# A PEER layer on one core: dense gates scattered into DRAM by accumulating indirect stores instead of built from one-hot products

## The chip, the cores and the metric

One Trainium2 chip, one NeuronCore of it, float32 throughout. The metric is device time in microseconds (us) from the first to the last instruction of the program, the median of several runs. The engines are TensorE (PE in the profile; PEld is its weight load), the vector engine (DVE), ScalarE (ACT), GpSimd (POOL) and SyncE (SP), each with its own instruction stream; they meet at semaphores. A name with a q behind it (SPq) is the queue side of an engine, on which it issues DMAs. All DMAs run on 16 DMA engines.

## What is computed

```python
BATCH, SEQ, D_MODEL = 1, 1024, 1024
SB_HEADS, SB_HEAD_DIM, Q_BLOCK = 8, 64, 128
PEER_HEADS, PEER_N_KEYS, PEER_TOPK = 8, 128, 16       # 128^2 single-neuron experts

h = layer_norm(x, ln0_g, ln0_b)
mix = concat(pool_mixer(h @ w_in[:, :512]), stick_breaking_attention(q, k, v)) @ w_out
h = layer_norm(DN_ALPHA * h + mix, ln1_g, ln1_b)
h = layer_norm(DN_ALPHA * h + peer(h), ln2_g, ln2_b)

def peer(x, w_query, sub_keys, u_table, v_table):
    q = (xt @ w_query).reshape(T, PEER_HEADS, 2, PEER_HALF_DIM)
    scores = jnp.einsum('thpc,pnc->thpn', q, sub_keys)
    top_s, top_i = lax.top_k(scores, PEER_TOPK)
    cand_s = top_s[:, :, 0, :, None] + top_s[:, :, 1, None, :]
    cand_i = top_i[:, :, 0, :, None] * PEER_N_KEYS + top_i[:, :, 1, None, :]
    best_s, best_pos = lax.top_k(cand_s, PEER_TOPK)
    expert_idx = jnp.take_along_axis(cand_i, best_pos, axis=-1)
    gate = jax.nn.softmax(best_s, axis=-1)
    # per token, over its 8 heads x 16 picks:
    act = jax.nn.gelu(einsum('td,thkd->thk', x, u_table[idx])) * gate
    out = einsum('thk,thkd->td', act, v_table[idx])
```

Each of the 1024 tokens picks 8 x 16 = 128 of 16,384 experts, an expert being one row of `u_table` and one of `v_table`. Two heads of a token can pick the same expert; its gates then add up.

## The kernel before

The tokens are 8 blocks of 128. The program is written out by hand: each engine has one stream, and the order within a stream is the order in the code. In time it goes through these stages.

- Normalization, the projection through `w_in` in chunks, the value projection, pooling.
- Attention in blocks of 128 queries (on TensorE the loop over b, from L846 on), each followed by the output projection with `w_out` (L855), which SP loads once at L379, as soon as the value projection is done; before the loop over blocks TensorE waits for it. `x1`, the normalized result, goes to DRAM.
- Query projection and scores, and on the vector engine the head loop `head`, over the 8 heads: two top-16 searches (`top16`), the candidate sums, a top-16 over 50 candidates, and then the lookup of the expert number. For the lookup L1172 compares each of the 128 picks of a partition (8 blocks of 16) with the 50 candidate places (128x6400), GpSimd multiplies that by the candidates' expert numbers (L492) and folds it twice (L496, L500), and `finish_head`, which runs one head later, sums what is left (L1133) and normalizes the gates (L1138 to L1140). L1175 and L1176 subtract the largest score ahead of the exponential on ScalarE (L661).
- The gate matrix of the dense half. The first 4 blocks of tokens (`GATHERED`) get their experts by gathers; for the other 4 (`DENSE`) all 16,384 experts are computed, and each expert's result is multiplied by the token's gate or zero. Their gates, a matrix of 16,384 experts by 512 tokens, 33.5 MB, are built in this stage: for each token the picks are on the partitions, the vector engine makes one-hot rows of both halves of the expert number (L1200, in `hot_batch`), GpSimd multiplies one of them by the gates (L506), TensorE multiplies the two for every token (L942), ScalarE copies the result out (L685), and SP stores it to `gates_scratch` (L399) block by block.
- The last stage, 32 groups of 4 tiles of 128 experts. Dense half: TensorE multiplies a u tile by the tokens (L956), ScalarE applies gelu (L724), the vector engine multiplies by the gate tile (L1250), TensorE multiplies by the v tile (L967), the vector engine adds the result to the sum (L1256). Gathered half, in the same 32 steps (units): GpSimd gathers 16 rows of u (L527) and 16 of v (L532) for each partition's token, and the vector engine takes the dot products (L1233) and adds the weighted rows (L1241). u tiles and gate tiles are loaded from ScalarE's queue (L702, L705), v tiles from SP's.
- The last normalization and the store of the output.

`idx_all` holds all expert numbers, `gate_all` all gates, 8 blocks x 128 picks for each partition. A `Steps` link is an instruction that counts up a semaphore and a wait for it.

Of the kernel before, what the change touches and what calls it, by code (L numbers as in the profile page):

```python
# [20 lines left out]
F32 = mybir.dt.float32  # L21
# [6 lines left out]
P = 128  # L28
# [26 lines left out]
BATCH = 8  # L55
HOT_RING = 4
BATCHES = DT // BATCH
BLOCK_BATCHES = P // BATCH
KEY_HALF = N_KEYS // 2
# [47 lines left out]
def layer_kernel(nc, x, ln0_g, ln0_b, w_in_chunks, w_v, pool_w, pool_b, pool_scale, w_out,  # L107
# [4 lines left out]
    g_dram = nc.dram_tensor("gates_scratch", (TILES, P, DT), F32).ap()  # L112
# [4 lines left out]
    with ctx:  # L117
# [10 lines left out]
        def region(kib, cols):  # L128
# [12 lines left out]
        pick_cols = region(48, 3 * DT).rearrange("p (r t) -> p r t", r=3)  # L141
        pick_rows = region(72.5, 3 * DT).rearrange("p (r t) -> p r t", r=3)

        key1_hot = hT[:, :, 0:DT].rearrange("p (s c) (t n) -> p s c t n", s=HOT_RING, n=N_KEYS)
        key2_hot = region(176, HOT_RING * BATCH * P).rearrange("p (s c t n) -> p s c t n", s=HOT_RING, c=BATCH // 4, t=4)

        gates = [[region(kib, KEY_HALF * P).rearrange("p (n t) -> p n t", n=KEY_HALF) for kib in slot]
                 for slot in ((32, 80), (112, 144))]
# [27 lines left out]
        match = [region(kib, BLOCKS * TOPK * CANDS).rearrange("p (g c) -> p g c", c=CANDS) for kib in (168, 80)]  # L176
# [16 lines left out]
        head_cols = small("head_cols", [P, TOPK])  # L193
        iota_k = small("iota_k", [P, N_KEYS])
# [13 lines left out]
        cand_e = [region(kib, BLOCKS * CANDS).rearrange("p (b k) -> p b k", b=BLOCKS) for kib in (105, 107)]  # L208
# [82 lines left out]
        picks_split = sem("picks_split")  # L291
        picks_turned = sem("picks_turned")
        picks_kept = sem("picks_kept")
        key1_gated = sem("key1_hot_gated")
        key1_ready = sem("key1_hot_ready")
        key2_ready = sem("key2_hot_ready")
        gates_done = sem("gates_done")
        gates_copied = sem("gates_copied")
        gates_stored = [sem(f"gates_stored{i}") for i in range(2)]
        match_ready = sem("match_ready")  # L300
        match_weighed = sem("match_weighed")
        match_folded = sem("match_folded")
# [42 lines left out]
        def per_token(r, t):  # L345

            return pick_rows[:, r, bass.ds(t * BATCH, BATCH)].rearrange("p (c t) -> p c t", t=4).unsqueeze(3).broadcast_to([P, BATCH // 4, 4, N_KEYS])


        @block.sync  # L350
        def _(sync):
# [44 lines left out]
            for b in range(DENSE):  # L396
                sync.wait_ge(gates_copied, BLOCK_BATCHES * (b + 1))
                for kh in range(2):
                    sync.dma_start(g_dram[kh * KEY_HALF:(kh + 1) * KEY_HALF, :, cols(b)].rearrange("n p t -> p n t"),  # L399
                                   gates[b % 2][kh]).then_inc(gates_stored[b % 2], 16)  # L400
                if b == DENSE - 2:

                    sync.wait_ge(gates_stored[0], 16 * DENSE)
                    sync.wait_ge(x1_stored, 16 * BLOCKS)
                    sync.dma_start(x1_all, x1_dram.rearrange("b p d -> p b d")).then_inc(x1_back, 16)
# [953 lines left out]
```

## Time and profile before

| | |
|---|---|
| median of 3 runs | 3280.87 us (3280.03 to 3287.15) |
| span of the profiled execution | 3281.7 us |
| PE busy | 2830.4 us, 86% |
| DVE busy | 2354.2 us, 72% |
| POOL busy | 1583.2 us, 48% |
| ACT busy | 454.2 us, 14% |
| moved by DMA | 788.61 MB, mean 240 GB/s |

The profile is of one execution; its span is that of the instructions, and its length is the profiled execution's own time for what follows. Busy shares are means over stages that differ. In the groups, a row gives the line of the kernel, engine, operation, what it writes and reads, the count, then busy us in all and mean ns of one, and behind the last bar the engine's idle time ahead of it with what ended it. [...]

### The profile page before, as it was taken

To read this page: it belongs to the slowest core of one execution; us is meant where nothing else is said; L and a number is where in the kernel's file an instruction comes from. 1 tells how busy PE (TensorE), PEld (TensorE's weight loads), DVE (VectorE), ACT (ScalarE), POOL (GpSimd) and SP (SyncE) were. 2 spreads that over 40 slices of the span, in tenths; PEclk is the share of its full clock that TensorE was granted. 3 is DMA by queue.
4 is the path that set the end of the run, shared out by engine and by line. 5 is a ranking of instruction groups with operands and counts; after the bars stand their busy time and mean duration, and the time that the engine had idled before them with its cause. 6 is when DMAs were issued, how large, how long until landed. Compare 5 with 4: busy or idle time off the path is not lost.

```text
span 3281.7 us, 30807 instructions
## 1 busy us (share of the span) xinstructions
PE 2830.4 (86%) x8284; PEld 1426.2 (43%) x8284; DVE 2354.2 (72%) x4247; ACT 454.2 (14%) x767; POOL 1583.2 (48%) x1248
## 2 busy tenths in 40 slices
PE   5999999999574246638999999999999999999996
PEld 3445556654232135533444444444444444444442
DVE  4202323228999989946888888888889888898878
ACT  1102445530000012220000000000000000010000
POOL 0000222312525266645666666666666666666663
PEclk9998999999787668878999999999999999999998
DMA  4101000000000003569999999999999999999995
GB/s 171 64 26 71 26 13 26 13 13 33 19 20 0 0 0 102 161 211 384 407 406 404 402 401 390 408 408 398 392 408 398 408 403 397 395 399 409 402 404 222
DMA packets 281808, 788.61 MB, mean 240 GB/s; under 512 B 22672, under 2 KB 88976, under 8 KB 281744
## 3 DMA queue, kind: packets, MB, share of 16 engines
q0 software_dynamic: 148608, 541.13, 41.9%
q1 hardware_dynamic: 93568, 141.56, 12.2%
q10 hardware_dynamic: 39568, 105.27, 8.3%
q14 instruction: 50, 0.41, 0.0%
q8 instruction: 14, 0.23, 0.0%
HBM read 741.74 MB, written 46.14 MB: 240 GB/s over the span
## 4 chain that ended last, share of the span: by engine, by line
PE 68%; issue 16%; DVE 6%; POOL 5%; DMA 2%; ACT 2%; DVEq 0%; ACTq 0%; POOLq 0%; SPq 0%
PE bank L967 27%; PE bank L956 26%; PE bank L769 5%; DVE arena L1200 4%; POOL arena L492 3%; PE bank L855 3%; PE bank L817 2%; PE bank L794 2%; POOL arena L496 1%; DMA arena<-in_peer_u,idx_u 1%; PE bank L834 1%; PE bank L824 1%; DMA gates_scratch<-arena 1%; PE bank L827 1%; ACT arena L600 1%
## 5 line engine op out<-in xcount | busy, mean ns | idle before, releaser
L956 PE MATMUL bank<-arena 128*128 128x512 f32 x2048 | 904.0, 595 | 39.8 <-DMA arena<-in_u_tiles 39.8
L967 PE MATMUL bank<-arena 128*128 128x512 f32 x2048 | 902.3, 594 | 5.9 <-DVE arena L1250 5.9
L527 POOL DMA_INDIRECT arena<-in_peer_u,idx_u x512 | 561.2, 1096 | 510.6 <-DVE arena L1233 358.3
L1233 DVE SCALAR_TENSOR_TENSOR arena<-arena 128x1024 f32<-128x1024 f32 x512 | 624.0, 1223 | 161.3 <-DMA arena<-in_peer_u,idx_u 137.9
L1241 DVE SCALAR_TENSOR_TENSOR arena<-arena,act_g 128x1024 f32 (+1 forms) x512 | 658.8, 1287 | 8.9 <-DVE act_g L1225 8.0
L532 POOL DMA_INDIRECT arena<-in_peer_v,idx_v x512 | 565.8, 1105 | 166.2 <-issue 145.1
L956 PEld LDWEIGHTS bank<-arena 128*128 128x128 f32 x2048 | 390.6, 191 | 532.6 <-issue 491.5
L967 PEld LDWEIGHTS bank<-arena 128*128 128x128 f32 x2048 | 390.2, 191 | 498.0 <-issue 491.0
L724 ACT ACTIVATE arena<-bank 128x512 f32<-128x512 f32 x128 | 76.4, 597 | 1541.2 <-PE bank L956 1540.8
L1256 DVE TENSOR_TENSOR arena<-arena,bank 128x512 f32<-128x512 f32 x256 | 170.7, 678 | 133.4 <-PE bank L967 133.3
L1200 DVE TENSOR_TENSOR arena<-iota_k,arena 128x1024 f32<-128x1024 f32 x128 | 252.5, 2049 | 3.5 <-ACT arena L677 3.5
L492 POOL TENSOR_TENSOR arena<-arena 128x6400 f32<-128x6400 f32 x8 | 100.4, 12553 | 315.5 <-DVE arena L1172 315.5
L942 PE MATMUL bank<-arena 128*128 128x128 f32 x1024 | 158.3, 318 | 99.1 <-POOL arena L506 96.4
L899 PE MATMUL bank<-arena 128*128 128x512 f32 x512 | 225.0, 597 | 1.1 <-ACT arena L623 1.1
L506 POOL TENSOR_TENSOR arena<-arena 128x1024 f32<-128x1024 f32 x64 | 173.0, 2703 | 91.0 <-DVE arena L1200 91.0
L942 PEld LDWEIGHTS bank<-arena 128*128 128x128 f32 x1024 | 144.1, 225 | 113.4 <-ACT arena L685 74.6
L476 POOL TENSOR_TENSOR arena<-arena 128x512 f32<-128x512 f32 x56 | 71.0, 1269 | 199.0 <-PE bank L824 101.9
L769 PE MATMUL bank<-arena 128*128 128x512 f32 x384 | 166.6, 595 | 0.0
L1077 DVE SCALAR_TENSOR_TENSOR arena<-bank,arena 128x512 f32<-128x512 f32 x72 | 49.7, 690 | 161.8 <-ACT arena L602 161.8
L899 PEld LDWEIGHTS bank<-arena 128*128 128x128 f32 x512 | 97.4, 193 | 117.5 <-issue 116.2
L921 PE MATMUL bank<-keys_sb,arena 128*128 128x128 f32 x256 | 42.5, 334 | 112.5 <-DVE arena L1151 101.3
L1056 DVE TENSOR_SCALAR arena<-bank,pool_bs 128x1024 f32<-128x1024 f32 x4 | 5.4, 1344 | 160.8 <-PE bank L801 160.8
(133 smaller groups left out, 2185.6 us busy)
## 6 DMA issues: line engine op xcount, KB each, us to landing
arena<-in_u_tiles ACTq DMA_DIRECT2D x128, 512.0 KB, 6.8
arena<-in_peer_v SPq DMA_DIRECT2D x32, 2048.0 KB, 15.5
gates_scratch<-arena SPq DMA_DIRECT2D x8, 4096.0 KB, 22.9
arena<-gates_scratch ACTq DMA_DIRECT2D x128, 256.0 KB, 8.2
arena<-in_wq_chunks SPq DMA_DIRECT2D x16, 512.0 KB, 3.3
arena<-in_peer_u,idx_u POOLq DMA_INDIRECT x512, 9.6
arena<-in_peer_v,idx_v POOLq DMA_INDIRECT x512, 9.8
arena<-in_x SPq DMA_DIRECT2D x8, 512.0 KB, 4.1
```

Of the source, the lines that this page charges most:

```text
L492: pool.tensor_tensor(match4, match4, cand_e[par].unsqueeze(2).broadcast_to([P, BLOCKS, TOPK, CANDS]), ALU.mult).then_inc(match_folded, 1)
L506: pool.tensor_tensor(key1_hot[:, par], key1_hot[:, par], per_token(2, t), ALU.mult).then_inc(key1_gated, 1)
L527: pool.indirect_dma_start(u_ring[:, k % U_RING, :], None, peer_u, bass.IndirectOffsetOnAxis(ap=idx_u[:, u_par, k:k + 1], axis=0)).then_inc ...
L532: pool.indirect_dma_start(v_ring[:, k % V_RING, :], None, peer_v, bass.IndirectOffsetOnAxis(ap=idx_v[:, v_par, k:k + 1], axis=0)).then_inc ...
L769: mm = pe.matmul(bank[:, 4 * half + s, :], w_ring[:, s, c, :], hT[:, c, cols(half, HALF)], start=(c == 0), stop=(c == DCH - 1))
L899: mm = pe.matmul(bank[:, 2 * (s % 2) + half, :], w_ring[:, s, c, :], hT[:, c, cols(half, HALF)], start=(c == 0), stop=(c == DCH - 1))
L942: mm = pe.matmul(bank[:, 2 * slot + t // 4, cols(t % 4)], key2_hot[:, slot, t // 4, t % 4, :], key1_hot[:, slot, t // 4, t % 4, :], start= ...
L956: mm = pe.matmul(bank[:, q % 2, :], ut_ring[:, q % 2, c, :], hT[:, c, DT:SEQ], start=(c == 0), stop=(c == DCH - 1))
L967: mm = pe.matmul(bank[:, 2 + o % OUT_RING, :], act_ring[:, s, cols(o // 2)], vt_ring[:, s, cols(o % 2, HALF)], start=(q == 0), stop=(q == ...
L1200: dve.tensor_tensor(hot[:, par], iota_k[:].unsqueeze(1).unsqueeze(1).broadcast_to([P, BATCH // 4, 4, N_KEYS]), per_token(r, t), ALU.is_equ ...
L1233: dve.scalar_tensor_tensor(row, row, 1.0, of_block(x1_all, b), ALU.mult, ALU.mult, accum_out=hid[:, par, k:k + 1]).then_inc(u_free, 1)
L1241: dve.scalar_tensor_tensor(of_block(res, b), v_ring[:, s, :], act_g[:, par, k:k + 1], of_block(res, b), ALU.mult, ALU.add).then_inc(v_free, 1)
```

## The change

The one-hot stage is taken out on all engines. In its place the gate matrix lies in four DRAM tensors, one for each dense block, `gates_scratch0` to `3`, each of 16,384 x 128 single elements. SP fills them with zeros early, from a region that GpSimd clears at the start; the region is a part of the one that `w_out` is later loaded into, so that load waits for the zeros to have landed. After each head GpSimd issues 4 x 16 indirect stores that add: a store takes one pick of one head and block, a gate for each of the 128 tokens (partitions), and adds it to the element `expert * 128 + token`. The four parts have a semaphore each, and a head's stores to a part wait for those of the head before. GpSimd then goes on to the gathers. The multiply and the whole sum of the lookup move to the vector engine, and a head is finished within itself, not one head later. ScalarE and SP load the first u tiles and v tiles once the heads are through, and the gate tiles and the last normalization's rows after all stores have landed. A gate tile is loaded by four DMAs.

```diff
+        zeros = region(96, ZERO_COLS)
...
+            sync.wait_ge(zeros_made, 1)
+            for part in g_parts:
+                rows = part.rearrange("(z p c) o -> z p (c o)", p=P, c=ZERO_COLS)
+                for n in range(ZEROINGS):
+                    sync.dma_start(rows[n], zeros).then_inc(gates_zeroed, 16)
             sync.wait_ge(v_done, BLOCKS)
+            sync.wait_ge(gates_zeroed, 16 * DENSE * ZEROINGS)
             sync.dma_start(wo, w_out.rearrange("(c p) d -> p c d", p=P)).then_inc(wo_loaded, 16)
...
-            for par in range(2):
-                sync.wait_ge(gates_stored[par], 16 * DENSE)
-            load_ln(ln2_g, ln2_b, ln2_rows)
+            sync.wait_ge(x1_stored, 16 * BLOCKS)
+            sync.dma_start(x1_all, x1_dram.rearrange("b p d -> p b d")).then_inc(x1_back, 16)
+            sync.wait_ge(head_picked, PEER_HEADS)
...
             load_v_group(0, 0)
             load_v_group(1, 1)
+            for d in range(DENSE):
+                sync.wait_ge(gate_added[d], 16 * PICKS)
+            load_ln(ln2_g, ln2_b, ln2_rows)
...
-            with pool.Fori(0, PEER_HEADS // 2) as i:
-                for par in range(2):
-                    pool.wait_ge(match_ready, 2 * i + par + 1)
...
-            def gate_batch(t, par):
...
+            def scatter_head(h):
+
+                pool.wait_ge(head_picked, h + 1)
+                for d in range(DENSE):
+                    need(pool, gate_added[d], 16 * TOPK * h)
+                    for k in range(TOPK):
+                        m = d * PICKS + h * TOPK + k
+                        pool.indirect_dma_start(g_parts[d], bass.IndirectOffsetOnAxis(ap=place_all[:, m:m + 1], axis=0),
+                                                gate_all[:, GATHERED * PICKS + m:GATHERED * PICKS + m + 1], None,
+                                                compute_op=ALU.add).then_inc(gate_added[d], 16)
+
+            pool.wait_ge(gates_zeroed, 16 * DENSE * ZEROINGS)
+            for h in range(PEER_HEADS):
+                scatter_head(h)
+
             pool.wait_ge(res_init, BLOCKS)
...
             def load_gate_tile(j, s):
-                act.dma_start(g_ring[:, s, :], g_dram[bass.ds(j, 1)].rearrange("o p t -> p (o t)")).then_inc(gt_loaded[s], 16)
-
+                for d in range(DENSE):
+                    act.dma_start(g_ring[:, s, cols(d)], g_tiles[d][bass.ds(j, 1)].rearrange("o p t -> p (o t)")).then_inc(gt_loaded[s], 16)
+
+            g_tiles = [part.rearrange("(j p t) o -> j p (t o)", j=TILES, p=P) for part in g_parts]
             for j in range(2):
                 load_u_tile(j, j)
+            for d in range(DENSE):
+                act.wait_ge(gate_added[d], 16 * PICKS)
+            for j in range(2):
                 load_gate_tile(j, j)
...
             def finish_head(h, par):
 
-                dve.wait_ge(match_weighed, h + 1)
-                steps.link(dve.tensor_reduce(expert_f, match[par][:, :, 0:FOLDED], AX.X, ALU.add))
+                match4 = match.rearrange("p (b k) c -> p b k c", k=TOPK)
+                steps.link(dve.tensor_tensor(match4, match4, cand_e.unsqueeze(2).broadcast_to([P, BLOCKS, TOPK, CANDS]), ALU.mult))
+                steps.link(dve.tensor_reduce(expert_f, match, AX.X, ALU.add))
...
+                dve.tensor_scalar(place_h, experts[:, GATHERED:], float(P), token_of[:], ALU.mult, ALU.add)
...
-                if not first:
-                    finish_head(h - 1, 1 - par)
-                flat_p = best_pf.rearrange("p b k -> p (b k)")
-                dve.tensor_tensor(match[par], iota_k[:, 0:CANDS].unsqueeze(1).broadcast_to([P, BLOCKS * TOPK, CANDS]),
-                                  flat_p.unsqueeze(2).broadcast_to([P, BLOCKS * TOPK, CANDS]), ALU.is_equal).then_inc(match_ready, 1)
-
...
+                flat_p = best_pf.rearrange("p b k -> p (b k)")
+                steps.link(dve.tensor_tensor(match, iota_k[:, 0:CANDS].unsqueeze(1).broadcast_to([P, BLOCKS * TOPK, CANDS]),
+                                             flat_p.unsqueeze(2).broadcast_to([P, BLOCKS * TOPK, CANDS]), ALU.is_equal))
+                finish_head(h, par)
```

SP's queue of the kernel before, from the first query weights (`in_wq_chunks`) to the first block of the attention stage:

```order
L377 DMA arena<-in_wq_chunks 128x1024 x4
L379 DMA arena<-in_w_out 128x8x1024
L385 DMA arena<-h_scratch 128x1024
L387 DMA x_scratch<-arena 128x1024
L86 UNCONDITIONAL_BRANCH
```

The same place of the changed kernel:

```order
L357 DMA arena<-in_wq_chunks 128x1024 x4
L362 DMA gates_scratch<-arena 128x4096 x16
L365 DMA arena<-in_w_out 128x8x1024
L371 DMA arena<-h_scratch 128x1024
L373 DMA x_scratch<-arena 128x1024
L83 UNCONDITIONAL_BRANCH
```

Sixteen stores of zeros have come between the query weights and `w_out`.

The vector engine of the kernel before, at the end of the second head; L1133 to L1140 finish the first head, L1172 to L1176 belong to the second:

```order
L1127 MAX_INDEX arena<-arena 128x8 x8
L1168 CAST arena<-arena 128x128
L1133 TENSOR_REDUCE arena<-arena 128x128
L1136 CAST arena<-arena 128x8x16
L1138 TENSOR_REDUCE gate_sum<-arena 128x8
L1139 RECIPROCAL gate_sum<-gate_sum 128x8
L1140 TENSOR_TENSOR arena<-arena,gate_sum 128x8x16
L1172 TENSOR_TENSOR arena<-iota_k,arena 128x6400
L1175 COPY gate_sum<-arena 128x8
L1176 TENSOR_TENSOR arena<-arena,gate_sum 128x128
```

The end of a head on the vector engine of the changed kernel:

```order
L1060 MAX_INDEX arena<-arena 128x8 x8
L1107 CAST arena<-arena 128x128
L1108 COPY gate_sum<-arena 128x8
L1109 TENSOR_TENSOR arena<-arena,gate_sum 128x128
L1111 TENSOR_TENSOR arena<-iota_k,arena 128x6400
L1066 TENSOR_TENSOR arena<-arena 128x6400
L1067 TENSOR_REDUCE arena<-arena 128x128
L1072 CAST arena<-arena 128x8x16
L1073 TENSOR_SCALAR arena<-arena,token_of 128x4x16
L1075 TENSOR_REDUCE gate_sum<-arena 128x8
L1076 RECIPROCAL gate_sum<-gate_sum 128x8
L1077 TENSOR_TENSOR arena<-arena,gate_sum 128x8x16
```

The match (L1111) stands behind the subtraction now, and the multiply (L1066) and the sum of all 6400 elements (L1067) follow it, and all of it is of the same head.

GpSimd of the kernel before, one head of its loop over the lookup, behind which the loop over L506 follows:

```order
L492 TENSOR_TENSOR arena<-arena 128x6400
L495 ISA
L496 TENSOR_TENSOR arena<-arena 128x128x25
L498 REGISTER_ALU
L500 TENSOR_TENSOR arena<-arena 128x128x12
```

GpSimd of the changed kernel, all that stands between its attention loop (L461) and the gathers (L494, L499):

```order
L461 REGISTER_ALU
L461 COMPARE_AND_BRANCH
L475 DMA gates_scratch<-arena 2097152x1 x512
L494 DMA arena<-in_peer_u,idx_u 128x1024 x17
L499 DMA arena<-in_peer_v,idx_v 128x1024
```

Its multiplies and folds are gone, and 512 stores stand ahead of the first gather.

## Rows read from the trace of the kernel before

**Rows 1.** Windows by stage: busy us per engine, clock, DMA share, GB/s.

```profile
213.00:294.00 81.00, 74.48 (x185) 36.31 (x186) 8.15 (x8) 12.77 (x22) 3.13 (x6) 0.92 0.17 65
...
700.00:1171.00 471.00, 273.47 (x794) 139.22 (x792) 412.31 (x1749) 20.03 (x27) 170.69 (x24) 0.80 0.04 15
1171.00:1471.00 300.00, 161.15 (x1036) 146.55 (x1036) 257.63 (x139) 78.81 (x139) 175.24 (x65) 0.80 0.43 126
...
1525.00:3252.00 1727.00, 1726.58 (x4016) 763.80 (x4016) 1468.82 (x2005) 105.03 (x179) 1106.38 (x1005) 1.00 1.01 399
```

**Rows 2.** Groups of instructions, 700 to 1171 us (the head loop).

```profile
L492 POOL TENSOR_TENSOR arena<-arena 128x6400 f32<-128x6400 f32 x8 | 100.4, 12553 | 315.5 <-DVE arena L1172 315.5
L1176 DVE TENSOR_TENSOR arena<-arena,gate_sum 128x128 f32<-128x128 f32 x8 | 100.4, 12552 | 1.2
...
L1172 DVE TENSOR_TENSOR arena<-iota_k,arena 128x6400 f32<-128x6400 f32 x8 | 54.6, 6825 | 1.2
...
L1133 DVE TENSOR_REDUCE arena<-arena 128x128 f32<-128x1664 f32 x7 | 13.2, 1886 | 1.0
...
L1138 DVE TENSOR_REDUCE gate_sum<-arena 128x8 f32<-128x128 f32 x7 | 2.0, 279 | 0.0
```

**Rows 3.** L1172: shortest, median, longest ns; first and last start.

```profile
L1172 DVE TENSOR_TENSOR arena<-iota_k,arena x8: 6824/6824/6826, 764.6 to 1144.6; 128x6400 f32<-128x6400 f32 x8
```

**Rows 4.** Timeline of SP's queue, 205 to 320 us.

```profile
212.63 0.34 SPq L377 DMA_DIRECT2D arena<-in_wq_chunks  x1
269.36 0.40 SPq L379 DMA_DIRECT2D arena<-in_w_out  x1
```

**Rows 5.** DMA, 271 to 281 us, where only `w_out` moves.

```profile
DMA packets 986, 4.04 MB, mean 404 GB/s; under 512 B 0, under 2 KB 0, under 8 KB 986
...
q1 hardware_dynamic: 986, 4.04, 100.5%
```

**Rows 6.** DMA issues of the whole run: KB, median us to landing.

```profile
arena<-in_peer_u,idx_u POOLq DMA_INDIRECT x512, 9.6
...
arena<-in_w_out SPq DMA_DIRECT2D x1, 4096.0 KB, 12.9
```

**Rows 7.** The chain that ended last, 205 to 320 us: start, us.

```profile
293.78 1.11 PE bank L846 x4
```

**Rows 8.** DMA, 1264 to 1290 us: stores of the gates alone.

```profile
q1 hardware_dynamic: 9951, 5.08, 68.6%
```

**Rows 9.** Timeline of GpSimd, 1470 to 1478 us: start, us, [idle before].

```profile
1472.24 1.05 POOL L527 DMA_INDIRECT arena<-in_peer_u,idx_u  x1 [35.04 <-DMA gates_scratch<-arena]
1473.59 0.96 POOL L527 DMA_INDIRECT arena<-in_peer_u,idx_u  x1 [0.30 <-issue]
1474.86 0.94 POOL L527 DMA_INDIRECT arena<-in_peer_u,idx_u  x1 [0.30 <-issue]
```

**Rows 10.** Timeline of GpSimd, 1800 to 1810 us.

```profile
1805.29 0.94 POOL L527 DMA_INDIRECT arena<-in_peer_u,idx_u  x1 [0.30 <-issue]
1806.54 1.41 POOL L532 DMA_INDIRECT arena<-in_peer_v,idx_v  x1 [0.30 <-issue]
```

**Rows 11.** Timeline of the vector engine, 1800 to 1810 us.

```profile
1805.91 1.22 DVE L1233 SCALAR_TENSOR_TENSOR arena<-arena 128x1024 f32<-128x1024 f32 x1 [1.86 <-DMA arena<-in_peer_u,idx_u]
```

**Rows 12.** The chain, 1440 to 1540 us (the last stage fills).

```profile
1476.11 17.73 DMA arena<-in_peer_u,idx_u
...
1495.93 11.57 DMA arena<-in_peer_u,idx_u
...
1524.72 10.20 PE bank L967 x16
```

**Rows 13.** DMA, 3000 to 3050 us.

```profile
DMA packets 5849, 20.42 MB, mean 408 GB/s; under 512 B 608, under 2 KB 608, under 8 KB 5849
```

**Rows 14.** The page, costliest groups: busy us, mean ns, idle before.

```profile
L527 POOL DMA_INDIRECT arena<-in_peer_u,idx_u x512 | 561.2, 1096 | 510.6 <-DVE arena L1233 358.3
...
L724 ACT ACTIVATE arena<-bank 128x512 f32<-128x512 f32 x128 | 76.4, 597 | 1541.2 <-PE bank L956 1540.8
```

More of the change, by code:

```diff
@@ L111, in layer_kernel @@
     h0_dram = nc.dram_tensor("h0_scratch", (BLOCKS, P, D), F32).ap()
-    g_dram = nc.dram_tensor("gates_scratch", (TILES, P, DT), F32).ap()
+    g_parts = [nc.dram_tensor(f"gates_scratch{d}", (TILES * P * P, 1), F32).ap() for d in range(DENSE)]
     v_tiles = peer_v.rearrange("(j e) d -> j e d", e=P)
@@ L174, in layer_kernel @@
         win_b = region(176, SEQ)
-        match = [region(kib, BLOCKS * TOPK * CANDS).rearrange("p (g c) -> p g c", c=CANDS) for kib in (168, 80)]
+        match = region(168, BLOCKS * TOPK * CANDS).rearrange("p (g c) -> p g c", c=CANDS)
+        place_all = region(124, DENSE * PICKS).bitcast(U32)
         idx_all = region(64, UNITS * TOPK + TOPK).bitcast(U32)
@@ L290, in layer_kernel @@
         res_init = sem("residual_scaled")
[L291 to L302, printed above, removed]
+        zeros_made = sem("zeros_made")
+        gates_zeroed = sem("gates_zeroed")
+        head_picked = sem("head_picked")
+        gate_added = [sem(f"gate_added{d}") for d in range(DENSE)]
         ut_loaded = [sem(f"u_tile_loaded{i}") for i in range(2)]
@@ L441, in _ @@
             pool.memset(idx_u[:], 0)
+            pool.memset(zeros, 0.0).then_inc(zeros_made, 1)
+            pool.iota(token_of[:], pattern=[[0, 1]], base=0, channel_multiplier=1, allow_small_or_imprecise_dtypes=True)
             pool.iota(iota_k[:], pattern=[[1, N_KEYS]], base=0, channel_multiplier=0, allow_small_or_imprecise_dtypes=True)
@@ L672, in _ @@
             gate_exps(PEER_HEADS - 1, 1)
[L675 to L690 removed]
+            act.wait_ge(head_picked, PEER_HEADS)
             act.wait_ge(x1_back, 16)
@@ L694, in _ @@
                 act.activation(res[:, b, :], x1_all[:, b, :], ACT.Copy, scale=ALPHA).then_inc(res_init, 1)
-            for par in range(2):
-                act.wait_ge(gates_stored[par], 16 * DENSE)
             def load_u_tile(j, s):
@@ L924, in _ @@
             peeled(pe, 4, query_chunks)
[L927 removed]
             pe.wait_ge(qp_copied, 16)
[L929 to L948 removed]
+            pe.wait_ge(score_free, 2 + 16)
             pe.sem_inc(out_done, OUTS)
@@ L1153, in head @@
                 steps.link(dve.tensor_scalar(top_if[:, 0], top_if[:, 0], float(N_KEYS), None, ALU.mult))
-                for lists, dst in ((top_s, cand), (top_if, cand_e[par])):
+                for lists, dst in ((top_s, cand), (top_if, cand_e)):
                     for a in range(5):
@@ L1178, in head_pair @@
             def head_pair(i):
-                first = isinstance(i, int)
-                if not first:
-                    steps.at(d_links * i - FINISH_LINKS)
-                head(2 * i, 0, first)
-                head(2 * i + 1, 1, False)
-                assert steps.k == d_links - FINISH_LINKS * first, steps.k
-            peeled(dve, PEER_HEADS // 2, head_pair)
-            steps.at(d_links * (PEER_HEADS // 2) - FINISH_LINKS)
-            finish_head(PEER_HEADS - 1, 1)
-            later = idx_all[:, GATHERED * PICKS:BLOCKS * PICKS]
@@ L1198, in hot_batch @@
-            def hot_batch(t, par):
-                for r, hot, ready in ((0, key1_hot, key1_ready), (1, key2_hot, key2_ready)):
-                    dve.tensor_tensor(hot[:, par], iota_k[:].unsqueeze(1).unsqueeze(1).broadcast_to([P, BATCH // 4, 4, N_KEYS]),
-                                      per_token(r, t), ALU.is_equal).then_inc(ready, 1)
-            for slot in range(HOT_RING):
-                hot_batch(slot, slot)
-            with dve.Fori(1, BATCHES // HOT_RING) as i:
-                for slot in range(HOT_RING):
-                    dve.wait_ge(gates_done, HOT_RING * (i - 1) + slot + 1)
-                    hot_batch(HOT_RING * i + slot, slot)
+                if not isinstance(i, int):
+                    steps.at(d_links * i)
@@ L1209, in _ @@
+                head(2 * i, 0)
+                head(2 * i + 1, 1)
+                assert steps.k == d_links, steps.k
+            peeled(dve, PEER_HEADS // 2, head_pair)
             dve.sem_inc(u_free, U_RING)
```

98 lines of the change are left out of this document (13 added, 85 removed).

## The prediction

> **What bounds the kernel now.** I read the windows by stage first, then the groups of the head stage, then single stretches in order of time. The windows [rows 1] show the stages that matter here. From 1525 to 3252 us TensorE is busy for 1726.6 of 1727 us at clock 1.00: the last stage is bound by its matmuls, with the DMA engines full beside it (share 1.01, 399 GB/s). From 700 to 1171 the vector engine carries the head loop (412 of 471 us busy). From 1171 to 1471 it builds the one-hot rows (257.6 of 300 us). This is the stage that the change takes out. Between 1471 and 1525 the last stage fills. In the early stretch, 213 to 294, TensorE is busy for 74.5 of 81 us and the DMA engines at 0.17: the weights `w_out` have room there.
>
> In the head loop one group looks odd. L1176 is a subtraction of 128 elements and takes 12.55 us, where L1138, over as many elements, takes 0.28; L492 on GpSimd, both of whose inputs lie in SBUF, takes 12.55 us as well [rows 2]. So the vector engine's instruction with two inputs in SBUF stands still until GpSimd's is through. A head is therefore paid for twice: its multiply on GpSimd also costs the vector engine its whole length. The eight heads start their match at 764.6 to 1144.6, 54.3 us apart [rows 3].
>
> **The sum, part by part.** All of it is made against the span of the profiled execution, 3281.7 us, which is 0.03% above the median of the runs, 3280.87.
>
> *Zeroing, early.* Sixteen stores of 128 x 16 KB are 33.55 MB. SP issues the load ahead of them at 212.6 [rows 4]. While only `w_out` moves, the queue carries 404 GB/s, 986 packets in 100.5% of ten us of sixteen engines, so 163 ns for one of 4 KB [rows 5]. 33.55 MB take 83 us: 213 + 83 + 2 for the landing = 298. `w_out` (12.9 us to landing [rows 6]) now waits for that and lands at 311. TensorE is through with the first block then and goes on to L846 at 293.8 [rows 7]; behind its wait stand the transposes, scores and output projection, and the vector engine's and ScalarE's whole loop over blocks. **+17.** From below 10; from above, at the rate of the 512-byte rows that the kernel stores now (9951 packets in 68.6% of 26 us, 28.7 ns each, some 285 GB/s [rows 8]), 118 us and +52.
>
> *The head loop.* Out: the hold in L1176, 12.55 to 0.29 (as L1138), -12.3. In: the multiply over 6400 elements, at the price of the match, 6.83; the reduction over 6400 in place of 1664 elements. L1133 and L1138 give (1886 - 279) ns over 1536 elements, 1.05 ns each [rows 2], so 6.84 for 1.89, +4.95; the positions 0.23; three more links of some 0.25. A head costs +0.5, period 54.8. The work shift is a draw: the vector engine takes over what it waited for. But a head is now finished inside itself: the first one's gates are ready at 764.6 + 0.5 + 6.8 + 6.8 + 6.8 + 2.3 = 787.8, the last one's at 787.8 + 7 x 54.8 = 1171.
>
> *The stores, GpSimd.* 512 of them, 64 a head, each of 128 single elements. The trace has no accumulating or indirect store. The nearest rows are the indirect gathers, also 128 descriptors from a column of indices: back to back they start 1.25 to 1.27 us apart [rows 9]. I take 1.25: 512 x 1.25 = 640. A head makes 80 us of them in 54.8, so GpSimd has a backlog from the first head on and the end of its queue sets the end.
>
> They don't run freely. One gather starts at 1805.29 and takes 0.94 us with the vector engine idle. The one that starts at 1806.54 takes 1.41, and ends 0.82 after the vector engine's L1233 (two inputs in SBUF) of 1805.91 to 1807.13 [rows 10, 11]. It was held until that instruction was over. The mean over the 512 u gathers is 1.10 us [rows 14]. The new head has two instructions of 6.83 us of this kind in a row, and each should hold one store: 13.7 us a head less the 1.25 us cycle that goes on at either edge, some 11.8. Seven heads overlap the stores: +83. GpSimd ends at 787.8 + 640 + 83 = 1511. Before, its first gather starts at 1472.2 [rows 9]. **+39.** The one-hot stage of 300 us is gone, and the queue of stores is longer than it by this much.
>
> [...]
>
> *The fill.* Before, from the first gather at 1472.2 to the first output matmul at 1524.7, 52.5 us; the first gather alone is waited for 17.7 us and the next 11.6 [rows 12], since two 2 MB value tiles and two u tiles start with it. Now these are loaded at 1171, and the gathers have the queues to themselves but for gate tiles and the LN rows. 5.2 MB at 404 GB/s are 13 us. **-10**, between 0 and -15.
>
> *Gate tiles.* A tile was one load of 128 rows of 2 KB and is four of 128 rows of 512 B. Four packets at 28.7 ns are 115; no row isolates a 2 KB packet, and at half of 163 it is 82. So 33 ns by 8 rows per engine by 128 tiles: 34 us of each engine's time. The engines are full: share 1.01 at 399 GB/s over the stage [rows 1], 408 in a good stretch [rows 13]. 2.2% of 1727 is 38 us of room, which the 34 nearly fill. **+5**, from 0 to 34. ScalarE's three further issues a tile lie in its waits for TensorE, 1540.8 us in all [rows 14].
>
> The rest costs nothing: the memset of zeros lies in GpSimd's wait for the first normalized block, and `x1` coming back and the eight scaling activations of ScalarE lie under the stores; uncovered these would cost what the stores now hide, some ten us. TensorE stands still from the last scores to the first hidden tile; its clock was 0.80 in the stage taken out [rows 1], so a cold start is in both.
>
> Sum: 17 + 39 - 10 + 5 = +51, against the median **3332 us**; within this case 3295 to 3380.
>
> **Rivals.**
> - *No hold (faster).* The stores run at 1.25 us through the long vector instructions. Against it: the held gather [rows 10, 11]. For it: the mean gather is only 0.16 us above the undisturbed 0.94 [rows 9, 14] although the vector engine was 85% busy [rows 1], so most were not held. GpSimd ends at 1428, 44 before the 1472.2; the sum is 17 - 44 - 10 + 5 = -32, 3249 us.
> - *A cheaper store (faster).* It moves 4 bytes a row, not 4096. With the hold, the sum turns negative when GpSimd ends before 1460, that is below 1.15 us a store. At 1.0 us it ends at 1383 and the time is 3204. Against: the gather's 0.94 us busy and 0.30 us between two don't wait for the rows to move; they are issue.
> - *A dearer store (much slower).* [...] The descriptors may need another source. At 1.5 us GpSimd ends at 1639, and the time is 3460; at 1.9 us (two gathers' busy time) at 1844, 3665. No row speaks for or against. [...]
> - *The waits between heads bite.* Each part's stores wait for those of the head before. 48 others lie between, 60 us, against a landing of 9.6 us for 512 KB gathers [rows 6]: only in the case above.
>
> **How the numbers follow.** Forecast 0.45; no hold 0.17; cheaper store 0.08; dearer store 0.25; anything else, as zeroing at 118 us with the rest, 0.05. No change within 0.2% (6.6 us, about what a measurement of this kernel can tell) would need two of them to cancel: 0.03. Faster 0.24, slower 0.73. The range takes in no hold and the dearer store up to 1.55 us: 3240 to 3500; below it lies the cheaper store, above it half of the dearer.
>
> **What would show it.** `w_out`'s load issued near 298 instead of 269, and TensorE waiting some 17 us for it. L1109, the subtraction, at 0.3 us; heads 54.8 apart. The stores 1.25 us apart, with two of about 6 us and more in each head. The last store some 340 us after the last head. The last stage at 1727 to 1760 us. I am wrong if the store's own price is another than the gather's, which carries 640 of the 723 us: 0.1 us there is 51 us.

## The result: 11% slower, and the profile after

The changed kernel takes 3643.82 us (median of 4 runs, 3643.13 to 3647.74) against 3280.61 for the kernel before, a ratio of 1.1103 with a 95% interval of [1.1087, 1.1119]. The forecast was 3332, with a range to 3500; the time lies above it, in the rival of the dearer store. The profiled span is 3646.1 us, 364.4 more than before. One row carries most of it, that of the 512 stores (L475): count, then shortest, median and longest ns, first and last start, and their time to landing.

```profile
L475 POOL DMA_INDIRECT gates_scratch<-arena x512: 1549/1549/7772, 806.8 to 1828.2; - x171
...
DMA to landing us min/median/max: 2.9/3.0/10.3
```

Two short stretches of GpSimd's timeline (start, us, [idle before]) show one store from the next: in the second head, and at the end of the queue, where the gathers follow.

```profile
836.60 1.55 POOL L475 DMA_INDIRECT gates_scratch<-arena  x1 [0.30 <-issue]
838.45 7.77 POOL L475 DMA_INDIRECT gates_scratch<-arena  x1 [0.31 <-issue]
846.53 6.67 POOL L475 DMA_INDIRECT gates_scratch<-arena  x1 [0.30 <-issue]
853.50 1.55 POOL L475 DMA_INDIRECT gates_scratch<-arena  x1 [0.31 <-issue]
...
1826.35 1.55 POOL L475 DMA_INDIRECT gates_scratch<-arena  x1 [0.30 <-issue]
1828.21 1.55 POOL L475 DMA_INDIRECT gates_scratch<-arena  x1 [0.30 <-issue]
1830.06 1.02 POOL L494 DMA_INDIRECT arena<-in_peer_u,idx_u  x1 [0.31 <-issue]
1831.38 0.97 POOL L494 DMA_INDIRECT arena<-in_peer_u,idx_u  x1 [0.30 <-issue]
1832.65 0.94 POOL L494 DMA_INDIRECT arena<-in_peer_u,idx_u  x1 [0.30 <-issue]
```

A store occupies GpSimd for 1.55 us and the next starts 0.30 later, 1.854 in all; the gathers right behind it cost what they did before [rows 9], 1.32 and then 1.27 from start to start (1.35 and 1.27 before). Two stores of the head are long, 7.77 and 6.67 us. The vector engine's timeline of the same stretch says what held them:

```profile
837.98 6.82 DVE L1111 TENSOR_TENSOR arena<-iota_k,arena 128x6400 f32<-128x6400 f32 x1
844.95 6.83 DVE L1066 TENSOR_TENSOR arena<-arena 128x6400 f32<-128x6400 f32 x1
851.92 6.82 DVE L1067 TENSOR_REDUCE arena<-arena 128x128 f32<-128x6400 f32 x1
```

The long store ends 1.42 us behind L1111 (846.22 to 844.80), the next one 1.42 behind L1066 (853.20 to 851.78), and beside L1067, which has one input, the stores run at 1.55 again. From the first store to the first gather 1023.3 us pass (806.8 to 1830.1): 512 x 1.854 = 949, and 74 of holds, that is of waits of stores for such vector instructions.

The rest of the change, in the same order as the prediction's sum. SP's queue, then the chain where TensorE waited for `w_out` (before at 293.78, [rows 7]):

```profile
213.24 0.34 SPq L357 DMA_DIRECT2D arena<-in_wq_chunks  x1
213.63 36.25 SPq L362 DMA_DIRECT2D gates_scratch<-arena  x16
296.49 0.40 SPq L365 DMA_DIRECT2D arena<-in_w_out  x1
```

```profile
309.73 1.11 PE bank L799 x4
```

The eight subtractions (L1109, before L1176 in [rows 2]) and matches (L1111, before L1172 in [rows 3]):

```profile
L1109 DVE TENSOR_TENSOR arena<-arena,gate_sum x8: 291/292/294, 783.4 to 1172.6; 128x128 f32<-128x128 f32 x8
```

```profile
L1111 DVE TENSOR_TENSOR arena<-iota_k,arena x8: 6817/6818/6819, 783.6 to 1172.8; 128x6400 f32<-128x6400 f32 x8
```

The hold of 12.55 us in the subtraction is gone, and a head takes 389.2 / 7 = 55.6 us. TensorE's own row in the page shows what the layer waits for now: between the scores and the first hidden tile it stands for 717.5 us, for the gate tiles that ScalarE's queue may load only when all stores have landed.

```profile
L889 PE MATMUL bank<-arena 128*128 128x512 f32 x2048 | 901.2, 593 | 718.6 <-ACTq L663 717.5
```

The last stage begins with the first weight load of L900 (before L967) and its last one starts 1742.0 us later; before it was 1725.9.

```profile
L900 PEld LDWEIGHTS bank<-arena x2048: 186/190/338, 1872.9 to 3614.9; 128*128 128x128 f32 x187
```

```profile
L967 PEld LDWEIGHTS bank<-arena x2048: 190/190/337, 1524.7 to 3250.6; 128*128 128x128 f32 x187
```

The second of these two rows is the kernel before. The changes against it, taken in order of time, add up to the whole: first gather +357.9 (1830.1 to 1472.2), the fill from there to the first output matmul -9.2 (43.3 to 52.5), the last stage +15.8 by its matmuls, together 364.5 of 364.4 (by the weight loads shown the stage is 16.1 longer).

### The profile page after: what moved, and what is told of

Read it like the earlier page. It is cut to its first block, busy times and chain, and to the rows that moved or that the text cites. A ratio compares the mean times of both kernels' runs of the same rounds, so it can differ in the third digit from the quotient of the medians.

```text
span 3646.1 us, 29065 instructions
## 1 busy us (share of the span) xinstructions
PE 2673.2 (73%) x7248; PEld 1279.9 (35%) x7248; DVE 2094.8 (57%) x4130; ACT 383.4 (11%) x636; POOL 2115.2 (58%) x1674
## 3 DMA queue, kind: packets, MB, share of 16 engines
q0 software_dynamic: 222336, 541.43, 44.0%
## 4 chain that ended last, share of the span: by engine, by line
PE 36%; POOL 26%; DMA 13%; issue 13%; DVE 7%; ACT 2%; another core or an unknown queue 1%; SPq 1%; DVEq 0%; ACTq 0%; POOLq 0%
POOL gates_scratch L475 24%; DMA arena<-in_peer_u,idx_u 12%; PE bank L900 11%; PE bank L889 11%; PE bank L722 5%; PE bank L808 3%; PE bank L770 2%; DVE arena L1147 1%; DVE arena L1155 1%; POOL arena L494 1%; DVE arena L1170 1%; SPq L362 1%; POOL arena L499 1%; PE bank L787 1%
## 5 line engine op out<-in xcount | busy, mean ns | idle before, releaser
L889 PE MATMUL bank<-arena 128*128 128x512 f32 x2048 | 901.2, 593 | 718.6 <-ACTq L663 717.5
L1147 DVE SCALAR_TENSOR_TENSOR arena<-arena 128x1024 f32<-128x1024 f32 x512 | 625.3, 1222 | 910.8 <-DMA arena<-in_ln_b 635.8
L475 POOL DMA_INDIRECT gates_scratch<-arena x512 | 867.1, 1694 | 260.7 <-issue 155.9
L900 PE MATMUL bank<-arena 128*128 128x512 f32 x2048 | 903.7, 594 | 13.5 <-DVE arena L1164 13.5
L494 POOL DMA_INDIRECT arena<-in_peer_u,idx_u x512 | 557.4, 1089 | 470.8 <-DVE arena L1147 370.3
L889 PEld LDWEIGHTS bank<-arena 128*128 128x128 f32 x2048 | 389.6, 190 | 1209.6 <-issue 1207.6
L499 POOL DMA_INDIRECT arena<-in_peer_v,idx_v x512 | 576.7, 1126 | 170.3 <-issue 165.1
L900 PEld LDWEIGHTS bank<-arena 128*128 128x128 f32 x2048 | 389.9, 191 | 507.9 <-issue 494.2
L852 PE MATMUL bank<-arena 128*128 128x512 f32 x512 | 227.6, 603 | 1.1 <-ACT arena L590 1.1
L722 PE MATMUL bank<-arena 128*128 128x512 f32 x384 | 167.2, 597 | 0.0
L852 PEld LDWEIGHTS bank<-arena 128*128 128x128 f32 x512 | 98.5, 195 | 119.3 <-issue 117.9
L808 PE MATMUL bank<-arena 128*128 128x512 f32 x256 | 111.7, 595 | 0.7 <-issue 0.7
L722 PEld LDWEIGHTS bank<-arena 128*128 128x128 f32 x384 | 73.4, 192 | 91.0 <-issue 91.0
L770 PE MATMUL bank<-arena 128*128 128x128 f32 x576 | 86.5, 299 | 15.3 <-ACT arena L575 6.9
## 6 DMA issues: line engine op xcount, KB each, us to landing
arena<-in_peer_v,idx_v POOLq DMA_INDIRECT x512, 10.3
```

The source lines that it names most:

```text
L475: pool.indirect_dma_start(g_parts[d], bass.IndirectOffsetOnAxis(ap=place_all[:, m:m + 1], axis=0), gate_all[:, GATHERED * PICKS + m:GATHER ...
L494: pool.indirect_dma_start(u_ring[:, k % U_RING, :], None, peer_u, bass.IndirectOffsetOnAxis(ap=idx_u[:, u_par, k:k + 1], axis=0)).then_inc ...
L499: pool.indirect_dma_start(v_ring[:, k % V_RING, :], None, peer_v, bass.IndirectOffsetOnAxis(ap=idx_v[:, v_par, k:k + 1], axis=0)).then_inc ...
L722: mm = pe.matmul(bank[:, 4 * half + s, :], w_ring[:, s, c, :], hT[:, c, cols(half, HALF)], start=(c == 0), stop=(c == DCH - 1))
L770: mm = pe.matmul(z[:, c, cols(hh)], k_stage[:, h // 2, :], q_pad[:, h, :], start=(hh == 0), stop=True, skip_group_check=True)
L808: mm = pe.matmul(y_ps[:, cols(half, HALF)], mix_t[:, c, :], wo[:, c, cols(half, HALF)], start=(c == 0), stop=(c == DCH - 1))
```

## The experiments

Most of the miss comes down to six tenths of a microsecond, 512 times. The questions were: is the 1.55 us the price of issuing an adding store, or does GpSimd wait for slow traffic of single elements in DRAM; are the long stores held by the vector engine; and what made the last stage longer. All ratios are to the kernel before.

### A list of prices

A small kernel without the layer: eight indirect DMAs each of several kinds with the vector engine idle, and then adding stores beside one kind of vector instruction at a time.

```python
            gather(lambda k: rows[:, k, :], peer_u, 0)                  # A rows of 4 KB
...
            store(tab4[1], one, 2, False)                               # C plain, 4 B
            store(tab4[2], one, 3, True)                                # D adding, 4 B
            store(tab512[0], lambda k: ones[:, 0:128], 4, False)        # E plain, 512 B
...
            store(tab4k[1], lambda k: ones[:], 7, True)                 # H adding, 4 KB
...
            m = dve.tensor_tensor(lhs[:], y, z, ALU.add)                                        # 0: two SBUF inputs
```

> Leaves the layer out; the output is zeros. Eight indirect DMAs of each kind one after another, first with the vector engine idle: gathers of 4 KB rows, gathers of 4-byte elements, plain stores of 4 B, adding stores of 4 B, plain and adding stores of 512 B, plain and adding stores of 4 KB. Then adding 4-byte stores beside one long vector instruction each: a tensor_tensor with two SBUF inputs (6.8 us), three with one input in PSUM, a reduction, a copy, a scalar_tensor_tensor, thirty short tensor_tensors; last, gathers and plain stores beside the long tensor_tensor. Theory A (the add is what costs, as a further source for each descriptor): gathers and all plain stores 0.94 us at 1.25 us apart, all adding stores 1.55 at 1.85, whatever their size. Theory B (a DRAM destination, or one element for each row, costs): plain 4-byte stores 1.55 too, and for B by size the 4-byte gathers as well. On the holds: theory H (any vector instruction with two SBUF inputs holds the reading of the indices): one store of up to 7 us beside the tensor_tensor and the scalar_tensor_tensor, none beside PSUM input or the reduction; a rival (every long vector instruction holds) has all of them long.

GpSimd's timeline with the vector engine idle. L76 is a gather (`rows`, 4 KB), L84 a plain store and L82 an adding one; `narrow` is 4 B a row, `wide` 4 KB.

```profile
44.58 0.94 POOL L76 DMA_INDIRECT rows<-in_peer_u,idx  x1 [0.30 <-issue]
...
78.35 0.96 POOL L84 DMA_INDIRECT narrow<-ones,idx  x1 [0.30 <-issue]
...
98.75 1.54 POOL L82 DMA_INDIRECT narrow<-ones,idx  x1 [0.30 <-issue]
...
145.06 0.95 POOL L84 DMA_INDIRECT wide<-ones,idx  x1 [0.30 <-issue]
...
164.48 1.54 POOL L82 DMA_INDIRECT wide<-ones,idx  x1 [0.30 <-issue]
```

A gather and a plain store cost the same, 0.94 to 0.96 us. Adding makes it 1.54, at 4 B and at 4 KB a row alike, so this is a price of issue and not of bytes, nor of single elements. This is theory A of the expectation. What in the issue takes the 0.6 us is not shown.

The same engines beside vector instructions: two inputs in SBUF (L123), one input in PSUM (L129), a copy (L139), then a gather and a plain store beside two inputs in SBUF.

```profile
179.85 6.81 DVE L123 TENSOR_TENSOR lhs<-zeros 128x6400 f32<-128x6400 f32 x1
180.67 7.41 POOL L82 DMA_INDIRECT narrow<-ones,idx  x1 [10.95 <-DVE small L120]
...
208.14 4.48 DVE L129 TENSOR_TENSOR lhs<-ps,zeros 128x2048 f32<-128x2048 f32 x2
208.69 1.54 POOL L82 DMA_INDIRECT narrow<-ones,idx  x1 [7.67 <-DVE small L120]
...
251.61 3.48 DVE L139 COPY lhs<-zeros 128x6400 f32<-128x6400 f32 x1
252.17 4.34 POOL L82 DMA_INDIRECT narrow<-ones,idx  x1 [7.07 <-DVE small L120]
...
330.13 7.06 POOL L76 DMA_INDIRECT rows<-in_peer_u,idx  x1 [7.06 <-DVE small L120]
...
352.10 6.80 POOL L84 DMA_INDIRECT narrow<-ones,idx  x1 [6.15 <-DVE small L120]
```

All three kinds of indirect DMA, adding store, gather and plain store, are held by an instruction with two SBUF inputs. The other vector instructions were tried with adding stores alone: the copy holds one too, against theory H, and the instruction with one PSUM input holds none (1.54 us). Beside a scalar_tensor_tensor with two SBUF inputs a store took 7.68 us, beside a reduction 1.54. The adding store goes on for 1.42 us after the instruction's end (188.08 to 186.66), the gather for 0.88 after its own (337.19 to 336.31). A series of thirty short two-input instructions (304.42 to 310.56) let one store through and held the second until the whole series was over, 5.15 us:

```profile
304.42 6.14 DVE L150 TENSOR_TENSOR lhs<-zeros 128x128 f32<-128x128 f32 x30
304.97 1.55 POOL L82 DMA_INDIRECT narrow<-ones,idx  x1 [7.26 <-DVE small L120]
306.83 5.15 POOL L82 DMA_INDIRECT narrow<-ones,idx  x1 [0.30 <-issue]
```

### The stores without the add

```diff
-                                                gate_all[:, GATHERED * PICKS + m:GATHERED * PICKS + m + 1], None,
-                                                compute_op=ALU.add).then_inc(gate_added[d], 16)
+                                                gate_all[:, GATHERED * PICKS + m:GATHERED * PICKS + m + 1], None).then_inc(gate_added[d], 16)
```

> The changed kernel with its 512 stores plain instead of adding: where two heads of a token pick the same expert only one gate is left. Theory A (the add costs 0.6 us of GpSimd's issue): stores 1.25 us apart, GpSimd ends near 806.8 + 640 + 80 = 1527 instead of 1830, time 3644 - 303 = about 3340. Theory B (the direction or the size costs): stores stay 1.85 apart, time 3644.

Measured: 3361.71 us, 1.0244 [1.0228, 1.0259], 282 us less than with the add; the stores still write 512 x 128 single elements, and where two heads pick the same expert only one gate is left.

```profile
L475 POOL DMA_INDIRECT gates_scratch<-arena x512: 965/969/7420, 806.1 to 1539.8; - x171
```

From the first store to the first gather (1541.1) 735 us, 512 x 1.27 = 650 and 85 of holds. So 288 of the 364.4 us that the span had gained hang on the add alone, and with the store at the gather's price the kernel lands where the forecast's sum had it, 1% above. The full layer and the small kernel agree, 0.97 to 0.96 us.

The two kinds of store are not the same work for the DMA engines. These are the packets of GpSimd's queue in the whole run, with the add and without it; in the kernel before it is 148,608 packets and 41.9%.

```profile
q0 software_dynamic: 222336, 541.43, 44.0%
```

```profile
q0 software_dynamic: 164992, 541.43, 41.4%
```

An adding store makes 144 packets ((222,336 - 148,608) / 512), a plain one 32. So this run alone could not tell the add from the number of packets. The small kernel can: plain stores of 4 KB rows also make 144 packets each (1152 for eight) and cost GpSimd 0.95 us.

### All stores behind the last head

```diff
             pool.wait_ge(gates_zeroed, 16 * DENSE * ZEROINGS)
+            pool.wait_ge(head_picked, PEER_HEADS)
             for h in range(PEER_HEADS):
                 scatter_head(h)
```

> The changed kernel with all 512 stores behind the last head, where the vector engine stands still. Theory (a store costs 1.854 us of GpSimd by itself, and the rest of the 1023 us were holds by the vector engine, 74 us): last head's gates ready at 1195, stores 1.854 us apart without one that is longer, the last at 1195 + 949 = 2144, span 3646 + 315 = 3961. Rival (the stores slow one another in DRAM, not the vector engine): longer stores remain, 1023 us, span 4035.

Measured: 3961.49 us in a single run, so without an interval, span 3959.9, against the 3961 of the theory.

```profile
L475 POOL DMA_INDIRECT gates_scratch<-arena x512: 1548/1548/1672, 1195.5 to 2142.8; - x171
```

Not one store is long now, the longest 1.67 us, and from the first to the first gather (2144.6) it is 949.1 us, 74.2 less than in the changed kernel. The holds were the vector engine's. Nothing in DRAM slowed the stores either: each starts 0.30 us after the end of the one before.

### Zeros later

Zeros come from a region of their own, so `w_out` needn't wait, and SP stores them in 64 pieces, 8 behind each block of attention.

```diff
-            sync.wait_ge(gates_zeroed, 16 * DENSE * ZEROINGS)
             sync.dma_start(wo, w_out.rearrange("(c p) d -> p c d", p=P)).then_inc(wo_loaded, 16)
...
+            for b in range(BLOCKS):
+                stage_c_block(b)
+                for n in range(8):
+                    sync.dma_start(z_rows[8 * b + n], zeros).then_inc(gates_zeroed, 16)
```

> The changed kernel with the zeros stored from a tile of their own in 64 stores of 512 KB, eight behind each block of the attention stage, so that w_out does not wait for them. Theory (the wait for w_out is all that zeroing costs, and is passed on in full to GpSimd's queue): the first store starts 16 us sooner, at 791, time 3644 - 16 = 3628. Rival (the zeros now delay the loads of the attention stage, whose landings it waits for): 3635 to 3660.

Measured: 3628.90 us, 1.1053 [1.1036, 1.1070]; `w_out` is issued at 269.4 as before and the first store starts at 788.4, 18.4 us earlier. The medians differ by 14.9 us, the profiled spans by 17.9 (3628.2). The zeroing's price was the place in the queue, not its 33.5 MB. The last stage is as long as in the changed kernel (1742.1 us by the same weight loads).

### The gate tile in four pieces, in the kernel before

```diff
-    g_dram = nc.dram_tensor("gates_scratch", (TILES, P, DT), F32).ap()
+    g_parts = [nc.dram_tensor(f"gates_scratch{d}", (TILES, P, P), F32).ap() for d in range(DENSE)]
...
-                act.dma_start(g_ring[:, s, :], g_dram[bass.ds(j, 1)].rearrange("o p t -> p (o t)")).then_inc(gt_loaded[s], 16)
+                for d in range(DENSE):
+                    act.dma_start(g_ring[:, s, cols(d)], g_parts[d][bass.ds(j, 1)].rearrange("o p t -> p (o t)")).then_inc(gt_loaded[s], 16)
```

> The kernel before, with its gates in four DRAM tensors and each gate tile loaded by four DMAs of 512-byte rows, as the changed kernel does; nothing else. Theory (the small packets fill the DMA engines in the last stage): first output matmul to last matmul 1742 us as in the changed kernel instead of 1727, time 3281 + 15 = 3296. Rival (the last stage of the changed kernel is longer for another reason, as the preloaded tiles or the phase in which the gathers start): 3281, within 3 us.

Measured: 3302.16 us, 1.0060 [1.0047, 1.0074], +20 in the span (3301.8). Of these 11.6 are in the last stage (L968 is the output matmul here) and 8.4 before its first output matmul. The expectation had 3296 and nothing ahead of the stage. The first gather starts 1.9 us later (1474.11), and 6.5 are in the fill, where the chain that ended last now runs over the gate tile loads on ScalarE's queue (L706), issues of up to 3.1 us.

```profile
L968 PEld LDWEIGHTS bank<-arena x2048: 186/190/337, 1533.1 to 3270.6; 128*128 128x128 f32 x187
```

### One tensor, rows of 2 KB again, in the changed kernel

All four blocks' gates in one tensor, at element `expert * 512 + token`, so that the same stores leave a layout whose tile is one load.

```diff
+    g_cells = nc.dram_tensor("gates_scratch", (TILES * P * DT, 1), F32).ap()
+    g_dram = g_cells.rearrange("(j p t) o -> j p (t o)", p=P, t=DT)
...
-                for d in range(DENSE):
-                    act.dma_start(g_ring[:, s, cols(d)], g_tiles[d][bass.ds(j, 1)].rearrange("o p t -> p (o t)")).then_inc(gt_loaded[s], 16)
+                act.dma_start(g_ring[:, s, :], g_dram[bass.ds(j, 1)].rearrange("o p t -> p (o t)")).then_inc(gt_loaded[s], 16)
```

> The changed kernel with its gates in one tensor, element expert * 512 + token, so that a gate tile is again one load of 2 KB rows; all else as it was, the zeros too. Theory (the 15.8 us that the last stage became longer are the 512-byte rows): first output matmul to last matmul goes back to some 1727 us, 3628. Rival (it is something else that the stores leave behind, as a colder start of the stage or the order of loads): no change, 3644.

Measured: 3632.74 us, 1.1068 [1.1053, 1.1083], 11.1 under the changed kernel in the medians and 15.0 in the spans of the profiled executions (3631.1); that of the changed kernel was 3.9 us above its median, so the medians are the fairer measure. The last stage is back at 1725.5 us (1725.9 before), the first store is where it was, and the first gather within a microsecond of it.

```profile
L898 PEld LDWEIGHTS bank<-arena x2048: 190/190/338, 1874.4 to 3599.9; 128*128 128x128 f32 x187
```

### Only as many stores as fit under a head

If the price is GpSimd's time and nothing else, 16 stores a head (30 us) lie under the vector engine's 55.6 and are free. So only the first dense block is stored by adding; the other three are built from one-hot products as before.

```diff
+SCATTERED = 1
+BUILT = DENSE - SCATTERED
+BATCHES = BUILT * BLOCK_BATCHES
...
+            for h in range(PEER_HEADS - 1):
+                scatter_head(h)
...
+            with pool.Fori(0, BATCHES // HOT_RING) as i:
+                for slot in range(HOT_RING):
+                    gate_batch(HOT_RING * i + slot, slot)
+
+            scatter_head(PEER_HEADS - 1)
```

> Only the first dense block's gates are stored by adding indirect stores, 16 a head; the other three blocks are built from one-hot products as in the kernel before (48 batches for 64). All gates lie in one tensor, a tile is one load of 2 KB rows, and only the first block's 8.4 MB are zeroed. The last head's 16 stores stand behind the one-hot multiplies of GpSimd. Theory (an adding store costs 1.85 us of GpSimd, held by two-input instructions): 16 stores are 30 us and two holds 14, under the head's period of 55.6 us, so the stores cost nothing; w_out is not late; the heads end some 8 us later than in the kernel before (each finished within itself), the one-hot stage is shorter by 16 batches of 4.6 us, 74; the last 16 stores lie in the 35 us in which GpSimd waited for the last gates to land. 3281 + 8 - 74 = 3215. Rival (the slow part is the traffic of single elements in DRAM, not the issue): the stores run on behind the heads and the last ones land late; no gain, 3270 or more.

Measured: 3222.38 us (3219.79 to 3224.42), 0.9814 [0.9799, 0.9829]: faster than both kernels. SP's queue, the stores, the matches, and the last stage, whose rows stand in this order:

```profile
213.91 21.61 SPq L397 DMA_DIRECT2D gates_scratch<-arena  x4
270.26 0.38 SPq L401 DMA_DIRECT2D arena<-in_w_out  x1
```

```profile
L515 POOL DMA_INDIRECT gates_scratch<-arena x128: 1547/1561/2016, 790.2 to 1410.1; - x128
```

```profile
L1191 DVE TENSOR_TENSOR arena<-iota_k,arena x8: 6818/6820/6821, 767.0 to 1155.9; 128x6400 f32<-128x6400 f32 x8
```

```profile
L981 PEld LDWEIGHTS bank<-arena x2048: 189/190/337, 1466.0 to 3191.4; 128*128 128x128 f32 x187
```

`w_out` is issued within a microsecond of [rows 4]. No store is longer than 2.02 us: 16 of them are through before the next head comes to its two long instructions, so even the holds that I had allowed for didn't come. The gain itself is in the one-hot batches that are left out. The one-hot products run from 1188.3 to 1378.0 (L956's first and last weight load; before 1187.1 to 1439.1), which is 62 us less for 16 batches, 3.9 each; I had taken 4.6 from the stage's whole length, which has a start and an end in it. The first gather is at 1414.16, 58.1 us earlier than in [rows 9], and the span is 59.1 shorter. The last stage takes 1725.4 us, as before. 3222 for 3215: the batches were worth 12 us less than expected, the heads cost 1 instead of 8, and the first gather followed the last batch 3 us later than before, with the last head's stores ahead of it.

## Why the prediction was wrong, point by point

**What bounds the kernel** held: the one-hot stage went, GpSimd's queue became the end of that stretch, and the direction was right.

**Zeroing, +17.** Measured 15.9 (309.73 to 293.78), with `w_out` issued at 296.5 for 298. Taken away by the zeros that come later, it gives back 15 us of the median.

**The head loop.** The subtraction fell from 12.55 to 0.29 us as foreseen, the reduction took 6.82 for 6.84, and the period is 55.6 for 54.8, a difference that lies under GpSimd's queue.

**The stores.** This is the step that failed. The prediction took the gathers' 1.25 us from [rows 9]: "I take 1.25: 512 x 1.25 = 640". An adding store starts every 1.854 us: 949. GpSimd's queue was put to end at 1511 + 17 = 1528 and ended at 1830, 302 later. The price makes 309 of that; the holds, 74 for 83, take 9 back, and the first store, some 2 us later than the sum had it, is the rest. The gather was the right neighbour for an indirect DMA, since a plain store costs 0.96 us; that also rules out the rival of the cheaper store, as 4 bytes a row cost what 4 KB do. What had no neighbour was the add, and I priced it at nothing. The rival of the dearer store named that gap and gave 3665 for 1.9 us. At 1.854 its own sum is 788 + 949 + 83 = 1820 for the end of the queue before the 17 of zeroing, and 3641 us for the time, against 3643.82. It is not that single elements in DRAM are slow: rows of 4 KB cost the same 1.54 us, and the store of single elements lands after 3.0 us. What is left is that the add makes the issue itself longer, 1.55 us for 0.97; whether by its descriptors, as the rival has it, no run shows.

**The hold.** Right in cause and nearly in size. Beside a tensor_tensor of 6.8 us with two SBUF inputs an adding store took 7.41 us, a gather 7.06 and a plain store 6.80, and 74.2 us were gone when the stores moved out of the heads. So the rival "no hold" is out.

**The fill, -10.** Measured -9.2. The clock granted to TensorE was 0.50 of full speed while it stood (1195 to 1830 us), 0.89 in the fill (0.85 before) and 1.00 in the last stage.

**The gate tiles, +5 (0 to 34).** Measured +15.8 in the last stage, inside the bounds. I let the 34 us of further DMA time fill the room of 38 almost without loss; in a stage whose DMA engines were already full (share 1.01 [rows 1]) nearly half of it came out as time. The kernel before with the same four loads shows it alone, +11.6 in the stage, and the single tensor takes 16.5 back. The time did not come from a late gate tile: the vector engine's waits in the last stage have no row for one. Nearly all of its waiting there is now for gathered rows; here are these rows, after and before (us in all, times, longest):

```profile
DVE arena L1147 <- DMA arena<-in_peer_u,idx_u: 254.1, 227, 4.3
```

```profile
DVE arena L1233 <- DMA arena<-in_peer_u,idx_u: 84.2, 77, 4.3
```

With four loads in the kernel before this wait is 244.2 us, with the single tensor in the changed kernel 82.6. Before, the vector engine also waited 133.3 us for TensorE's output matmuls, so it had time in hand; in the changed kernel that is 1.7. The gate multiply L1164 stands behind the dot products in the vector engine's stream, and TensorE waits for it: 13.5 us inside the stage in the changed kernel, 9.8 with four loads in the kernel before, none in the kernel before and with the single tensor. At one such place L1147 starts at 3197.00, when its gathered rows have landed, L1164 follows at 3199.35, and TensorE, idle for 3.61 us, goes on at 3200.26. So the price of the small rows is paid through the gathers that share the DMA engines.

Rows of 512 bytes moved at some 285 GB/s [rows 8], those of 4 KB at 404 [rows 5]. The direction does not explain it, since the zeros, which are stores like those of [rows 8] but with 16 KB a row, took 82.9 us for 33.55 MB (213.63 to 296.49), some 405 GB/s.

**Waits between heads** never bit: a store lands within 10.3 us at most, and 48 others lie between, 89 us of issue.

**The chances.** 0.45 on the forecast and 0.25 on the dearer store was too much trust for a price that had no row: 640 of 723 us of the queue hung on it. The range ended at 1.55 us a store, where the only bound from above that I had named was 1.9, two gathers' busy time.

## What to carry to other kernels

Price an indirect DMA by the engine that issues it: here 1.25 to 1.27 us of GpSimd for a gather or plain store of 128 rows, 1.85 for an adding store, at 4 bytes a row as at 4 KB. Work moved to GpSimd was free only up to the time the engine has under its neighbours. With 16 stores a head (30 us under a head's 55.6) in place of a quarter of the one-hot batches the kernel became 1.9% faster, with 64 (119 us) in place of all of them 11% slower, by the same instruction. And where one term carries most of a sum and its operation has no row, let the range follow the farthest bound that you can name for it, and lay out what such stores leave behind so that the reader of it still gets long rows: rows of 2 KB in place of 512 bytes took 16.5 us off the last stage here.

## What the runs showed of the hardware that I had not expected

- The add costs 0.6 us of issue an indirect store, the same for 128 rows of 4 bytes and of 4 KB (1.54 to 0.96 us busy). Why is open.
- Even a plain copy on the vector engine (3.48 us) holds a store, which took 4.34 us; and a store caught in a run of short two-input instructions waits for the end of the run, not of one of them (5.15 us).
- Adding to 65,536 scattered elements does not slow down over the queue: the landing stays at 3.0 us in the median, 10.3 at most. But it is not free for the DMA engines. From 1200 to 1800 us they are busy 0.26 of the time, for 8 GB/s. By the whole runs (44.0% of 3646.1 us against 41.9% of 3281.7) the 144 packets of a store take some 50 ns each, an estimate. Sixteen engines over the 1.854 us from one store to the next have 206 ns for each, so they stay well inside it.
